# Two transformer blocks on one core: the order of ScalarE's work between the experts and the second block

## The chip, the cores and the metric

The program runs on one core of one Trainium2 chip. The metric is the device time of one execution in microseconds (us), the median over several runs; lower is better.

## What is computed

Two blocks over 256 tokens of 1024 channels. The first block ends in a mixture of 16 experts, and its output is normalised with a final gain. The second block normalises that again and multiplies it with `w_in` (1024 by 5640). Only the seam between the two matters here:

```python
def rms_norm(x, g):
    xf = x.astype(jnp.float32)
    y = xf * lax.rsqrt(jnp.mean(xf * xf, axis=-1, keepdims=True) + EPS)
    return (y * g.astype(jnp.float32)).astype(x.dtype)
...
        x = x + hier_moe(rmsnorm(x, norm2_g[l]), ...)
    return rmsnorm(x, final_norm_g)          # end of the first block
...
        h = rms_norm(x, norm_mix_g[layer])   # start of the second block
        z = h @ w_in[layer]
        y_a = hgrn2_mixer(z[..., OFF_HG_Q:OFF_HG_F], z[..., OFF_HG_F:OFF_HG_I], ...)
```

## The kernel before, in words

**Numbers in two parts.** Every product of large matrices is made from three products of rounded halves: each operand is split into a high part (rounded to fp32r) and a low part (what the rounding left). ScalarE writes the high part, VectorE subtracts it from the source for the low part, and TensorE (PE) adds high·high, high·low and low·high into one PSUM bank.

**Weights.** They come in 147 chunks of at most 1 MB. SyncE loads them in a fixed order into four `raw` buffers (RAW = 4, L449), each load behind the low part of the chunk four places earlier (`w_ready`). `ahead(i)` splits all chunks up to number i + 2 (SPL = 3 pairs of `w_hi`, `w_lo` buffers): ScalarE's copy is L537, VectorE's subtraction L1759. A split of chunk j waits until PE has used chunk j - 3 (`w_used`). The chunks in question are the last expert's down projection and `HGQF[0]` to `HGQF[3]`, 256 columns each of the second block's `w_in`; behind them come the chunks `TOK2`.

**The order of work** is written out by hand for each engine, as one stream of instructions per engine with semaphores between them. There is no planner: what stands ahead in an engine's stream runs ahead.

**The seam.** The norms of both blocks are not waited for. PE turns the raw `x_tok` (tokens on partitions) to channels on partitions in two halves (`turn_half(2, 0)` and `turn_half(2, 1)`, L1068, eight 128x128 transposes each, into banks 4, 5 and 6, 7); `high` (L547, ScalarE) and `low` (L1769, VectorE) scale each of the eight 128-channel slices k = 0 to 7 by the product of both gains (`gain_mix`) and split it into `h_hi` and `h_lo`. The roots of the mean squares are multiplied in behind the product: `squares(2, c)` (L569, ScalarE) sums squares of half c of x, L596 those of x times the final gain (`xg`, L1807, VectorE), VectorE works out the means from L1818 on, ScalarE takes the root (L599), and PE spreads the reciprocals over all partitions with `root_rows(7, 1)` (L1076), which stands behind `HGQF[2]` in PE's stream. VectorE copies that out (L1800) and scales each bank with it (L2356).

PE's stream at the seam: the last expert's products and the sum over experts (L1537 to L1546), `turn_half(2, 0)`, `HGQF[0]` for k = 0 to 3 (24 matmuls at L1026, L1028, L1029), `turn_half(2, 1)`, `HGQF[1]` for k = 0 to 3, `HGQF[0]` and `HGQF[1]` for k = 4 to 7, `HGQF[2]`, the root rows, `HGQF[3]`. The matmuls of `HGQF[0]` wait for `h_lo` with `wait_h` (semaphore `s_h`, one more for each slice): before slice k they want k + 1 slices, but never fewer than two. The other chunks wait for their own weights only.

ScalarE's stream at the seam is `final_and_mix` (from L584). A first activation (`primed`, one element) at L586 is there to bring the table of the square root in ahead of its use. VectorE's stream is its own `final_and_mix` (from L1803): both halves of the experts' sum are added to `x_tok` (L2251), then `low` for k = 0 to 3, the low part of `HGQF[1]`, `xg`, `low` for k = 4 to 7, the low part of `HGQF[2]`, and the means.

Of the kernel before, what the change touches and what calls it, by code (L numbers as in the profile page):

```python
# [69 lines left out]
def two_block_program(nc, x, positions, norm1_g, w_in, b_gate, conv_w, a_log, dt_bias, a_norm_g,  # L70
# [7 lines left out]
    with ctx:  # L78
# [3 lines left out]
        def sem(name):  # L82
            return ctx.enter_context(nc.semaphore(name))
# [110 lines left out]
        def bank(b, n=1):  # L194
            return ps[:, 512 * b:512 * (b + n)]
# [26 lines left out]
        def split3(ap, a):  # L222
            return ap.rearrange("p (a b) -> p a b", a=a)

        def split4(ap, a, b):
# [95 lines left out]
        gain_mix = small[:, 456:464]  # L321
# [11 lines left out]
        s_sq, s_ms, s_rt_n, s_xn, s_xt, s_hhi, s_h = (sem(n) for n in (  # L333
            "squares_summed", "mean_square", "root", "x_normed", "x_transposed", "h_high", "h_ready"))
# [186 lines left out]
        def _(act):  # L521
# [7 lines left out]
            def ahead(i, end=N_CH):  # L529

                while split_at[0] < min(i + SPL, end):
                    j = split_at[0]
                    _, kt, n = chunks[j]
                    act.wait_ge(w_in_sem[j % RAW], 16 * (j // RAW + 1))
                    if j >= SPL:
                        act.wait_ge(w_used, j - SPL + 1)
                    act.activation(w_hi[:, j % SPL, 0:kt * n], raw[:, j % RAW, 0:kt * n],  # L537
                                   ACT.Copy).then_inc(w_high, 1)
                    split_at[0] += 1

            def high(turn, gains, bs=range(4)):

                for b in bs:
                    act.wait_ge(s_xt, 4 * turn + b + 1)
                    for k in (2 * b, 2 * b + 1):
                        src = bank(TURN_BANK[turn][b] if turn else b)
                        act.activation(h_hi[:, k, :], split3(src, 2)[:, k % 2, :], ACT.Copy,  # L547
                                       scale=gains[:, k:k + 1]).then_inc(s_hhi, 1)
# [15 lines left out]
            def squares(turn, c):  # L564

                cols = slice(512 * c, 512 * c + 512)
                act.wait_ge(s_x_half, 2 * (turn - 1) + c + 1)
                for t in range(NT):
                    act.activation(junk[:, t, cols], x_tok[:, t, cols], ACT.Square,  # L569
                                   accum_out=ssq4[:, c, t:t + 1]).then_inc(s_sq, 1)  # L570
# [12 lines left out]

            def final_and_mix():  # L584

                act.activation(primed, ones[:, 0:1], ACT.Sqrt)  # L586
                squares(2, 0)
                high(2, gain_mix, (0, 1))
                squares(2, 1)
                ahead(HGQF[0])  # L590
                high(2, gain_mix, (2, 3))
                for c in range(2):
                    cols = slice(512 * c, 512 * c + 512)
                    act.wait_ge(s_xg, c + 1)
                    for t in range(NT):
                        act.activation(junk2[:, t, cols], xg[:, t, cols], ACT.Square,  # L596
                                       accum_out=ssg4[:, c, t:t + 1]).then_inc(s_sq, 1)
                act.wait_ge(s_ms, 4)
                act.activation(rms4, rms4, ACT.Sqrt).then_inc(s_rt_n, 2)  # L599
# [306 lines left out]


            final_and_mix()
            for c in range(4):
                ahead(HGQF[min(c + 1, 3)])  # L910
# [96 lines left out]
        def _(pe):  # L1007
# [6 lines left out]
            def weights_still(i, outs, a_hi, a_lo, turn=None, ks=None, first=0, last=True):  # L1014


                hi, lo = chunk(i)
                kt = chunks[i][1]
                whole = ks is None
                ks = range(kt) if whole else ks  # L1020
                for c, o in enumerate(outs):
                    cols = slice(P * (first + c), P * (first + c) + P)
                    for k in ks:
                        if turn is not None and c == 0:
                            wait_h(turn, k)
                        pe.matmul(o, hi[:, k, cols], a_hi[:, k, :],  # L1026
                                  start=(k == 0 and (whole or c == 0)), stop=False)
                        pe.matmul(o, hi[:, k, cols], a_lo[:, k, :], start=False, stop=False)  # L1028
                        last_mm = pe.matmul(o, lo[:, k, cols], a_hi[:, k, :], start=False,  # L1029
                                            stop=(k == kt - 1 and (whole or c == len(outs) - 1)))  # L1030
                if last and ks[-1] == kt - 1:
                    last_mm.then_inc(w_used, 1)

            def weights_move(i, outs, a_hi, a_lo, first, end, turn=None, k0=0, sig=None):

                hi, lo = chunk(i)
                kt, n = chunks[i][1:]
                for (t, c), o in outs.items():
                    tok = slice(P * t, P * t + P)
                    cols = slice(512 * c, min(n, 512 * c + 512))  # L1040
                    for k in range(kt):
                        if turn is not None and t == 0:
                            wait_h(turn, k0 + k)
                        pe.matmul(o, a_hi[:, k, tok], hi[:, k, cols], start=(first and k == 0), stop=False)  # L1044
                        pe.matmul(o, a_hi[:, k, tok], lo[:, k, cols], start=False, stop=False)  # L1045
                        last_mm = pe.matmul(o, a_lo[:, k, tok], hi[:, k, cols], start=False,  # L1046
                                            stop=(end and k == kt - 1))
                return last_mm if sig is False else last_mm.then_inc(w_used if sig is None else sig, 1)
# [29 lines left out]

            def wait_h(turn, k):

                pe.wait_ge(s_h, 8 * turn + max(k + 1, 2))

            pe.wait_ge(s_const, 1)
            pe.wait_ge(s_rows, 144)
# [352 lines left out]
            def small_cols(b, cols, ks, turn=None):  # L1437

                o = bank(b)[0:cols.stop - cols.start, 256:512]
                for k in ks:  # L1440
                    if turn is not None:
                        wait_h(turn, k)
                    pe.matmul(o, rt_hi[:, k, cols], h_hi[:, k, :], start=(k == 0), stop=False)
                    pe.matmul(o, rt_hi[:, k, cols], h_lo[:, k, :], start=False, stop=False)
                    m = pe.matmul(o, rt_lo[:, k, cols], h_hi[:, k, :], start=False, stop=(k == KD - 1))
                if ks[-1] == KD - 1:
                    m.then_inc(s_cols_ps, 1)
# [178 lines left out]
            for n in range(len(LEVELS) + 1):  # L1626
# [9 lines left out]
                b, k = 1 + n // 2, n % 2  # L1636
# [91 lines left out]
            for c in range(2):  # L1728
                outs = {(t, 0): bank(2 * c + t) for t in range(NT)}
                turn = 4 if c == 0 else None  # L1730
# [778 lines left out]
```

## Time and profile before

| | us |
|---|---|
| median of 3 runs | 929.11 |
| lowest and highest of the 3 | 927.48, 929.55 |
| the profiled execution, its own time | 929.7 |
| its span in the profile | 928.0 |

How to read it: the profile is of one execution, and all times of instructions are counted from the start of its span. The execution's own time is 1.7 us more than the span. PE is the engine that is busy nearly throughout; ScalarE (ACT) and VectorE (DVE) feed it. A wait in brackets in a timeline is idle time of the engine ahead of the instruction, and what ended it.

### The profile page before, as it was taken

The page shows a single profiled execution, that of the slowest core. Times are in us where ns is not written, and L with a number is a line of the kernel's source. Part 1 is how long each engine was busy: PE and PEld are TensorE (multiplying, and loading weights), DVE is VectorE, ACT ScalarE, POOL GpSimd, SP SyncE. Part 2 cuts the span into 40 slices and gives each one's busy share as a digit, 9 for nine tenths or more (in the row PEclk, how much of TensorE's full clock was granted, in tenths as well). Part 3 has the DMA queues.
Part 4 walks back from the last instruction along what each step waited for, and adds up shares of the span by engine and source line. Part 5 has one row for each costly group of instructions (what it writes and reads, how often), then busy time and mean ns, then how long its engine had stood idle before and what let it go on. Part 6 is the DMA issues. An engine that isn't in the chain of part 4 may idle for free.

```text
span 928.0 us, 16498 instructions
## 1 busy us (share of the span) xinstructions
PE 882.8 (95%) x7197; PEld 814.8 (88%) x7197; DVE 629.2 (68%) x762; ACT 486.5 (52%) x585; POOL 44.5 (5%) x66
## 2 busy tenths in 40 slices
PE   5999998998997999999989899989999999999998
PEld 3998898998876999999979788989989999999986
DVE  4877568599746964569876887795476655455464
ACT  5448633466444753457764744655545444333363
POOL 6000051000000000000000000121000000000000
PEclk9999999999997999999999999999999999999999
DMA  7655410242204985469964455342444565655521
GB/s 232 219 167 178 136 49 4 92 137 92 92 0 186 364 312 193 176 238 360 361 216 146 157 170 158 97 138 91 170 155 155 195 209 191 207 175 189 182 91 45
DMA packets 87310, 156.01 MB, mean 168 GB/s; under 512 B 6092, under 2 KB 59717, under 8 KB 83270
## 3 DMA queue, kind: packets, MB, share of 16 engines
q1 hardware_dynamic: 86486, 154.64, 49.0%
q8 instruction: 56, 0.92, 0.4%
q10 hardware_dynamic: 752, 0.33, 0.1%
q14 instruction: 16, 0.13, 0.0%
HBM read 153.90 MB, written 1.05 MB: 167 GB/s over the span
## 4 chain that ended last, share of the span: by engine, by line
PE 78%; DVE 14%; ACT 5%; issue 2%; DMA 0%; POOL 0%; ACTq 0%; DVEq 0%; POOLq 0%
PE ps L1026 9%; PE ps L1029 9%; PE ps L1028 9%; PE ps L1044 7%; PE ps L1046 7%; PE ps L1045 7%; DVE w_lo L1759 5%; PE ps L1464 4%; PE ps L1465 4%; PE ps L1466 4%; PE ps L1242 3%; ACT w_hi L537 2%; PE ps L1537 2%; PE ps L1539 2%; PE ps L1538 2%
## 5 line engine op out<-in xcount | busy, mean ns | idle before, releaser
L1759 DVE TENSOR_TENSOR w_lo<-raw,w_hi 128x2048 fp32r<-128x2048 f32 (+2 forms) x147 | 334.5, 2281 | 142.8 <-ACT w_hi L537 141.7
L537 ACT ACTIVATE w_hi<-raw 128x2048 fp32r<-128x2048 f32 (+2 forms) x147 | 277.8, 1893 | 75.7 <-PE ps L1046 27.4
L1026 PE MATMUL ps<-h_hi,w_hi 128*128 128x256 f32 x768 | 220.2, 287 | 7.7 <-DVE h_lo L1769 3.7
L1028 PE MATMUL ps<-h_lo,w_hi 128*128 128x256 f32 x768 | 218.0, 284 | 0.0
L1029 PE MATMUL ps<-h_hi,w_lo 128*128 128x256 f32 x768 | 218.0, 284 | 0.0
L1026 PEld LDWEIGHTS ps<-h_hi,w_hi 128*128 128x128 f32 x768 | 148.1, 193 | 8.7 <-issue 6.1
L1028 PEld LDWEIGHTS ps<-h_lo,w_hi 128*128 128x128 f32 x768 | 148.1, 193 | 1.7 <-issue 1.4
L1029 PEld LDWEIGHTS ps<-h_hi,w_lo 128*128 128x128 f32 x768 | 148.0, 193 | 0.0
L1044 PE MATMUL ps<-w_hi,h_hi 128*128 128x512 f32 (+1 forms) x240 | 94.6, 394 | 0.5 <-DVE h_lo L2149 0.5
L1045 PE MATMUL ps<-w_lo,h_hi 128*128 128x512 f32 (+1 forms) x240 | 93.3, 389 | 0.0
L1046 PE MATMUL ps<-w_hi,h_lo 128*128 128x512 f32 (+1 forms) x240 | 93.3, 389 | 0.0
L1464 PE MATMUL ps<-w_hi,arena_rounded 128*128 128x256 f32 x320 | 91.6, 286 | 0.7 <-DVE w_lo L1759 0.6
L1465 PE MATMUL ps<-w_lo,arena_rounded 128*128 128x256 f32 x320 | 89.9, 281 | 0.0
L1466 PE MATMUL ps<-w_hi,arena_rounded 128*128 128x256 f32 x320 | 89.9, 281 | 0.0
L1464 PEld LDWEIGHTS ps<-w_hi,arena_rounded 128*128 128x128 f32 x320 | 60.3, 188 | 1.8 <-DVE w_lo L1759 1.1
L1465 PEld LDWEIGHTS ps<-w_lo,arena_rounded 128*128 128x128 f32 x320 | 60.3, 188 | 0.7
L1466 PEld LDWEIGHTS ps<-w_hi,arena_rounded 128*128 128x128 f32 x320 | 60.3, 188 | 0.0
L1044 PEld LDWEIGHTS ps<-w_hi,h_hi 128*128 128x128 f32 x240 | 45.5, 190 | 8.8 <-DVE h_lo L2149 0.7
L1046 PEld LDWEIGHTS ps<-w_hi,h_lo 128*128 128x128 f32 x240 | 45.5, 190 | 8.7
L1045 PEld LDWEIGHTS ps<-w_lo,h_hi 128*128 128x128 f32 x240 | 45.6, 190 | 8.1
L517 POOL TENSOR_TENSOR arena<-arena 128x512 f32<-128x512 f32 x8 | 14.9, 1859 | 497.9 <-ACT arena L652 497.8
L1044 PE MATMUL ps<-w_hi,o_hi 128*128 128x512 f32 x96 | 37.8, 394 | 0.3 <-DVE o_lo L2184 0.3
(433 smaller groups left out, 1366.0 us busy)
## 6 DMA issues: line engine op xcount, KB each, us to landing
raw<-in_w_in SPq DMA_DIRECT2D x36, 1024.0 KB, 5.2
raw<-in_w_exp_up SPq DMA_DIRECT2D x16, 1024.0 KB, 4.9
raw<-in_w_exp_down SPq DMA_DIRECT2D x16, 1024.0 KB, 5.0
raw<-in_w_exp_gate SPq DMA_DIRECT2D x15, 1024.0 KB, 4.9
raw<-in_w_ffn_gate SPq DMA_DIRECT2D x11, 1024.0 KB, 5.4
raw<-in_w_ffn_up SPq DMA_DIRECT2D x11, 1024.0 KB, 5.3
raw<-in_w_ffn_down SPq DMA_DIRECT2D x11, 1024.0 KB, 5.0
raw<-in_w_out SPq DMA_DIRECT2D x8, 1024.0 KB, 5.1
```

Of the source, the lines that this page charges most:

```text
L537: act.activation(w_hi[:, j % SPL, 0:kt * n], raw[:, j % RAW, 0:kt * n], ACT.Copy).then_inc(w_high, 1)
L1026: pe.matmul(o, hi[:, k, cols], a_hi[:, k, :], start=(k == 0 and (whole or c == 0)), stop=False)
L1028: pe.matmul(o, hi[:, k, cols], a_lo[:, k, :], start=False, stop=False)
L1029: last_mm = pe.matmul(o, lo[:, k, cols], a_hi[:, k, :], start=False, stop=(k == kt - 1 and (whole or c == len(outs) - 1)))
L1044: pe.matmul(o, a_hi[:, k, tok], hi[:, k, cols], start=(first and k == 0), stop=False)
L1045: pe.matmul(o, a_hi[:, k, tok], lo[:, k, cols], start=False, stop=False)
L1046: last_mm = pe.matmul(o, a_lo[:, k, tok], hi[:, k, cols], start=False, stop=(end and k == kt - 1))
L1242: m = pe.matmul(by_head(o, rows_c, h), left[rows_c, t, h, :], right(rows_c, h), start=True, stop=True)
L1464: pe.matmul(o, xs_hi[:, k, slots], hi[:, w_k, :], start=(k == 0), stop=False)
L1465: pe.matmul(o, xs_hi[:, k, slots], lo[:, w_k, :], start=False, stop=False)
L1466: last_mm = pe.matmul(o, xs_lo[:, k, slots], hi[:, w_k, :], start=False, stop=(k == KD - 1))
L1759: dve.tensor_tensor(w_lo[:, j % SPL, 0:kt * n], raw[:, j % RAW, 0:kt * n], w_hi[:, j % SPL, 0:kt * n].bitcast(F32), sub).then_inc(w_ready, 1)
```

## The change

In ScalarE's stream, the high parts of x's first half (k = 0 to 3) are put at the front, ahead of the squares of the first half and of the small activation with its table load. The squares of the second half follow the table load as before. The high parts of the second half (k = 4 to 7) come ahead of the split of the next chunk (`HGQF[2]`), where they stood behind it. In PE's stream, the matmuls of turn 2 wait for one slice ahead of slice 0, where they waited for two. Nothing is computed otherwise or elsewhere.

```diff
             def final_and_mix():
 
+                high(2, gain_mix, (0, 1))
+                squares(2, 0)
                 act.activation(primed, ones[:, 0:1], ACT.Sqrt)
-                squares(2, 0)
-                high(2, gain_mix, (0, 1))
                 squares(2, 1)
+                high(2, gain_mix, (2, 3))
                 ahead(HGQF[0])
-                high(2, gain_mix, (2, 3))
                 for c in range(2):
                     cols = slice(512 * c, 512 * c + 512)
                     act.wait_ge(s_xg, c + 1)
...
             def wait_h(turn, k):
 
-                pe.wait_ge(s_h, 8 * turn + max(k + 1, 2))
+                pe.wait_ge(s_h, 8 * turn + max(k + 1, 2 - (turn == 2)))
```

ScalarE's stream at the seam, from behind the last split of the expert stage (the high part of `HGQF[1]`) to the squares of `xg`. Before:

```order
L586 ACT_TABLE_LOAD
L586 ACTIVATE small<-ones 128x1
L569 ACTIVATE arena,small<-x_tok 128x512 [waits x_half_ready]
L569 ACTIVATE arena,small<-x_tok 128x512
L547 ACTIVATE h_hi<-ps,small 128x256 [waits x_transposed]
L547 ACTIVATE h_hi<-ps,small 128x256
...
L569 ACTIVATE arena,small<-x_tok 128x512 [waits x_half_ready]
...
L537 ACTIVATE w_hi<-raw 128x2048 [waits w_used,chunk_loaded_1]
L547 ACTIVATE h_hi<-ps,small 128x256 [waits x_transposed]
...
L596 ACTIVATE arena,small<-arena 128x512 [waits x_times_gain_ready]
```

The same stretch of ScalarE's stream after the change:

```order
L547 ACTIVATE h_hi<-ps,small 128x256 [waits x_transposed]
L547 ACTIVATE h_hi<-ps,small 128x256
...
L569 ACTIVATE arena,small<-x_tok 128x512 [waits x_half_ready]
...
L588 ACT_TABLE_LOAD
L588 ACTIVATE small<-ones 128x1
L569 ACTIVATE arena,small<-x_tok 128x512 [waits x_half_ready]
...
L547 ACTIVATE h_hi<-ps,small 128x256 [waits x_transposed]
...
L537 ACTIVATE w_hi<-raw 128x2048 [waits w_used,chunk_loaded_1]
L596 ACTIVATE arena,small<-arena 128x512 [waits x_times_gain_ready]
```

The first four high parts moved ahead of one table load, one small activation and two squares; the last four moved ahead of the split L537. There is one table load in either stretch. The streams of VectorE, PE, GpSimd and SyncE keep their rows.

PE's stream from the end of the experts (L1546) into `HGQF[0]`, with the same rows before and after:

```order
L1546 MATMUL ps<-arena_rounded 128x512 x3
L1068 MATMUL ps<-ident,x_tok 128x128 [waits x_half_ready]
L1068 MATMUL ps<-ident,x_tok 128x128 x7
L1026 MATMUL ps<-h_hi,w_hi 128x256 [waits h_ready,w_ready]
L1028 MATMUL ps<-h_lo,w_hi 128x256
L1029 MATMUL ps<-h_hi,w_lo 128x256
L1026 MATMUL ps<-h_hi,w_hi 128x256 [waits h_ready]
```

Nothing moved here. Each of the first four slices waits for `h_ready` ahead of its first matmul; the change lowers the count that the very first of these waits wants, from two slices to one.

## Rows read from the trace of the kernel before

**Rows 1.** The page: the span, and the chain that ended last by engine.
```profile
span 928.0 us, 16498 instructions
PE 78%; DVE 14%; ACT 5%; issue 2%; DMA 0%; POOL 0%; ACTq 0%; DVEq 0%; POOLq 0%
```

**Rows 2.** Busy times by stretch: PE, PEld, DVE, ACT, POOL, granted clock, DMA share, GB/s.
```profile
476.00:480.00 4.00, 3.67 (x18) 2.20 (x16) 3.18 (x4) 3.69 (x4) 0.00 (x0) 1.00 0.47 173
480.00:483.20 3.20, 0.00 (x0) 0.00 (x0) 1.05 (x4) 3.20 (x10) 0.00 (x0) 1.00 0.01 3
488.00:501.00 13.00, 13.00 (x110) 13.00 (x110) 9.39 (x20) 6.19 (x13) 0.00 (x0) 1.00 0.59 189
```

**Rows 3.** Timeline of PE at the seam: start, length, idle before and releaser.
```profile
478.80 1.09 PE L1068 MATMUL ps<-ident,x_tok 128*128 128x128 f32 x8
483.28 0.36 PE L1026 MATMUL ps<-h_hi,w_hi 128*128 128x256 f32 x1 [3.39 <-DVE h_lo L1769]
483.71 0.28 PE L1026 MATMUL ps<-h_hi,w_hi 128*128 128x256 f32 x1
486.23 1.03 PE L1068 MATMUL ps<-ident,x_tok 128*128 128x128 f32 x8
487.02 0.36 PE L1026 MATMUL ps<-h_hi,w_hi 128*128 128x256 f32 x1
```

**Rows 4.** The chain of waits across the seam: start, length, what.
```profile
476.78 1.91 ACT w_hi L537
478.70 1.28 ACT L586
480.00 0.20 ACT small L586
482.26 0.89 DVE h_lo L1769 x2
```

**Rows 5.** Timeline of ACT at the seam.
```profile
480.11 0.62 ACT L569 ACTIVATE arena<-x_tok 128x512 f32<-128x512 f32 x1
481.34 1.54 ACT L547 ACTIVATE h_hi<-ps,small 128x256 fp32r<-128x256 f32 x4
482.77 0.63 ACT L569 ACTIVATE arena<-x_tok 128x512 f32<-128x512 f32 x1
484.00 1.92 ACT L537 ACTIVATE w_hi<-raw 128x2048 fp32r<-128x2048 f32 x1
486.87 1.58 ACT L547 ACTIVATE h_hi<-ps,small 128x256 fp32r<-128x256 f32 x4 [0.95 <-PE ps L1068]
488.31 0.65 ACT L596 ACTIVATE arena<-arena 128x512 f32<-128x512 f32 x1
```

**Rows 6.** Timeline of DVE at the seam.
```profile
477.52 2.58 DVE L2251 TENSOR_TENSOR x_tok<-x_tok,ps 128x1024 f32<-128x1024 f32 x2
483.83 2.28 DVE L1759 TENSOR_TENSOR w_lo<-raw,w_hi 128x2048 fp32r<-128x2048 f32 x1
486.03 2.36 DVE L1807 TENSOR_TENSOR arena<-x_tok,rep 128x1024 f32<-128x1024 f32 x2
488.30 1.66 DVE L1769 SCALAR_TENSOR_TENSOR h_lo<-ps,small,h_hi 128x256 fp32r<-128x256 f32 x4
493.53 0.49 DVE L1794 TENSOR_SCALAR arena<-ident,small 128x128 f32<-128x128 f32 x2
```

**Rows 7.** All eight slices of h: length in ns, least, median, most.
```profile
L547 ACT ACTIVATE h_hi<-ps,small x8: 457/470/489, 481.3 to 488.0; 128x256 fp32r<-128x256 f32 x8
L1769 DVE SCALAR_TENSOR_TENSOR h_lo<-ps,small,h_hi x8: 477/478/484, 482.3 to 489.5; 128x256 fp32r<-128x256 f32 x8
```

**Rows 8.** The chain of waits behind the root rows, and PE's next wait.
```profile
501.65 0.46 PE ps L1076 x4
502.13 0.44 DVE arena L1800
523.93 2.02 PE L1634 MATMUL ps<-arena 128*128 128x128 f32 x16 [1.99 <-DVEq L2371]
```

## The prediction

> **What bounds the kernel now.** I read the page first. PE holds 78% of the chain that ended last in a span of 928.0 us [rows 1], so time is won only where PE stands still, or on the way to what it stands still for. Next the busy times by stretch: from 480.0 to 483.2 us PE did nothing, the DMA engines moved 3 GB/s, and ScalarE (ACT) was busy for all of the 3.20 us [rows 2]. The timeline of PE has this hole as one wait of 3.39 us, ended by VectorE's (DVE's) `h_lo`; behind it PE runs gapless to 501 us [rows 2, 3] and beyond, to its next wait at 523.93 [rows 8].
>
> The chain of waits says what the hole is made of: the split of `HGQF[1]` on ACT (476.78 to 478.69), the table load (1.28 us), the small activation, the two squares, `h_hi`, two slices of `h_lo`, the first matmul [rows 4]. Load, small activation and squares have nothing to do with `h_hi`; they only stand ahead of it in ACT's stream. The reader should see that the transposes, the true input of `h_hi`, began at 478.80 [rows 3], 2.54 us ahead of the `h_hi` at 481.34 [rows 5].
>
> The profiled execution took 929.7 us for a span of 928.0; the median is 929.11. I work in differences inside the span and take them off the median.
>
> **The start of `h_hi`.** What leaves ACT's path is the stretch from 478.70 to 481.34: load and small activation 1.41 us (478.70 to 480.11), squares 1.23 us (480.11 to 481.34) [rows 4, 5], together 2.64 us. Not all of it is won, since the transposes come last then. How long `h_hi` starts behind the first transpose is shown by the second half: ACT was idle there, PE began at 486.23 and `h_hi` at 486.87, so 0.64 us [rows 3, 5]. For the first half that gives 478.80 + 0.64 = 479.44, as ACT is free from 478.70. The eight transposes took 1.09 us there against 1.03 [rows 3], so 479.50 is the late end. **Gain 1.90 us** (1.84 at the late end).
>
> **DVE.** `h_lo` started 0.92 us behind `h_hi` (481.34, 482.26 [rows 4, 5]), so it would start at 480.36. DVE first has to finish the two sums into `x_tok`, 477.52 + 2.58 = 480.10 [rows 6]: 0.26 us to spare. It would then read two banks of PSUM while ACT reads a third, a pair that the trace does not show. The nearest rows: the eight `h_hi`, some beside DVE's reads of PSUM and some not, took 457 to 489 ns, the eight `h_lo` 477 to 484 [rows 7]. Four times 32 ns is 0.13 us at most, and I take 0.
>
> **The lowered wait.** Two `h_lo` span 0.89 us and one takes 0.48 [rows 4, 7], so one slice alone comes 0.41 us earlier. But DVE makes a slice in (1.66 - 0.48) / 3 = 0.39 us [rows 6], while PE uses up the first in 0.43 us (483.28 to 483.71) and each later one in (486.23 - 483.71) / 7 = 0.36 [rows 3]. PE now runs close behind DVE. With 0.14 us from the end of an `h_lo` (482.26 + 0.89 = 483.15) to the matmul (483.28) [rows 3, 4], slices 0 to 3 could start at 480.98, 481.38, 481.77, 482.16, and PE without waits would take them at 480.98, 481.41, 481.77, 482.13. Three waits that end in the last moment may each cost the 0.07 us by which a first slice is longer than a later one. So 0.41 less 0.03 to 0.25; I take 0.10, since only the waits of slices 2 and 3 should bite. **Gain 0.30 us.** Its bounds: 0.41 with no loss, 0 if PE has to start over for every slice.
>
> **Sum at the hole: 1.90 + 0.30 = 2.20 us**, bounds 1.7 and 2.3. About 1.2 us of idle time would remain of the 3.39.
>
> **What was covered and must stay covered.** From here all times are with the change.
> - `HGQF[1]`'s low part. DVE reached it 1.57 us behind its first `h_lo` (482.26, 483.83) and took 2.28 [rows 4, 6]: 481.93 to 484.21. PE wants it behind 24 matmuls and eight transposes, at 487.02 - 2.20 = 484.82 [rows 3]. 0.5 us to spare, including the step of 0.14.
> - The second half of `h_hi`, now behind squares and table load. ACT: four `h_hi` from 479.44 take 1.43 us (481.34 to 482.77), squares 1.23, load and small activation 1.41, squares 1.23 (482.77 to 484.00) [rows 5]: free at 484.74. The transposes, 2.20 earlier, start at 484.03, so their data are there at 484.67. DVE is busy with the low part and `xg` for 2.20 + 2.27 us (483.83, 486.03, 488.30 [rows 6]) until 486.40; slice 4 is ready at 486.40 + 0.48 + 0.14 = 487.02. PE wants it 24 matmuls (2.88 us) behind 484.82, at 487.70. 0.7 us to spare, and DVE, not ACT, sets it: ACT alone would allow 484.74 + 0.92 + 0.62 = 486.28.
> - `HGQF[2]`. ACT splits it from 484.74 + 1.44 = 486.18 on instead of 484.00 [rows 5], which is later in spite of everything else being earlier; it ends at 488.10, just behind DVE's arrival at 486.40 + 1.57 = 487.97. Its low part ends about 490.4, and PE wants it near 493.5 (four times 24 matmuls in 2.95, 2.88, 2.88 and 2.88 us and the eight transposes in 0.79, behind 480.98 and the 0.10 lost, come to 493.5). Cover 3 us. The load four chunks on goes out behind this low part, so it too is earlier than before.
> - The means and the root. The four squares of `xg` on ACT follow the split, at about 488.0 (before: 488.31 [rows 5]), so this branch gains only 0.3 us there and 1.3 us at the means, which waited for DVE before. The diagonal for the root rows stood at 493.53 + 0.49 [rows 6] and PE reads it at 501.65 [rows 8], at 499.45 with the change: 6.8 us of cover or so.
>
> **Behind the seam.** The root rows follow `HGQF[2]` on PE, and DVE copied them out at 502.13, at once behind PE [rows 8]; that chain of DVE and ACT steps leads to PE's wait at 523.93. Both PE and that chain hang on PE's own time at 501.65, so both move by the same 2.2 us. Where PE is idle later, DVE's or ACT's work released by PE ends it; the share of DMA in the chain is 0% [rows 1]. I count the 2.2 us through to the end.
>
> **A rule weighed.** Row first: the table load took 1.28 us and the small activation began at 480.00, 0.02 us behind the load's end [rows 4]. The Trainium skill ("ScalarE: Activation LUTs", section "What ACT_TABLE_LOAD costs") has 1.28 us for the load and a further drain of about 1.38 us for each switch, 2.66 in all. By that the load, which now stands between the two halves, would hold ACT to 486.12 and leave the second half of `h_hi` ready for PE at 487.66, with no more than 0.04 us of cover; the sum would still be 2.2. The trace speaks against the drain, as no gap follows the load, and I go by the trace.
>
> **The forecast.** 929.11 - 2.20 = **926.9 us** (927.5 by the profiled execution). Chance 0.80.
>
> **Rival A: PE falls back to DVE's pace.** The lowered wait returns nothing, or `HGQF[1]`'s low part slips by over 0.5 us because the sums into `x_tok` and `h_hi` slow each other. For: covers of 0.26 and 0.5 us are thin. Against: the lengths in [rows 7] hardly vary. Gain 1.7 us: 927.4. Chance 0.12.
>
> **Rival B: no change, the time is given back behind the seam.** Something not tied to PE would have to set the wait at 523.93 or a later one. For: the branch of the means moves by 1.3 us only. Against: its 6.8 us of cover, and the DMA's 0%. Or the change does not do what it says, if ACT's first `h_hi` waits anyway, as it would if the transposes were the late part; they began 2.54 us ahead. Time 929.1, chance 0.05.
>
> **Rival C: slower, by ACT between the halves.** One mechanism: the first half now runs under the old table, and if squares and copies needed another, each change of function would load again and delay the second half of `h_hi`. PE would stand at slice 4 of `HGQF[0]`. ACT has 487.70 - 486.28 = 1.42 us to spare, so one more load (1.30 us) costs nothing; the gain is gone when ACT is 1.42 + 2.20 = 3.6 us late, three loads; it is 0.2% slower at 5.5 us. With five more loads, 6.5 us late: 929.11 - 2.20 + 6.5 - 1.42 = 932.0. For: the order of functions did change. Against: ACT's stream shows one load in this stretch before and one after. Chance 0.03.
>
> **How the numbers follow.** About 0.2% (1.86 us) is what a measurement of this kernel can tell from no change, and the three runs before spread over 2.07 us (927.48 to 929.55). The sum's own bounds are 1.7 to 2.3 us, so 926.8 to 927.4; a median of a few runs may fall 0.9 us to either side, which gives 925.9 to 928.3. I set the range from 925.8 to 928.4. Rival A lies in it; B and C are left out with 0.08. The forecast's 2.2 us is only 0.34 us over the bound of 1.86. Under it I give faster by over 0.2% some 0.74 (0.59 of 0.80), under A 0.4 (0.05 of 0.12); the rest of both is within 0.2%, with B's part. Faster 0.64, same 0.33, slower 0.03.
>
> **What would show it right or wrong.** In the changed profile: the first `h_hi` near 479.4; `h_lo` at 480.4; PE's first matmul of `HGQF[0]` near 481.0 and its idle time near 1.2 us in place of 3.39; no new wait of PE at `HGQF[1]` (484.8), at slice 4 (487.7) or at `HGQF[2]`; the table load near 482.1, once; the root rows near 499.4 and PE's next waited-for matmul near 521.7; the span near 925.8. The prediction is wrong if `h_lo` starts at 480.4 and PE does not follow, if a wait of over 0.3 us appears between 484 and 500, or if the root rows are 2 us early and the end is not.

## The result and the profile after

| | before | changed |
|---|---|---|
| median of 19 runs each, us | 927.23 | 924.49 |
| lowest and highest | 926.3, 933.7 | 922.9, 928.48 |
| the profiled execution, its own time | 929.7 | 923.62 |
| its span | 928.0 | 921.6 |

The ratio of the changed kernel's time to before's is 0.9968, with a 95% interval of 0.9955 to 0.9981: 3.0 us less, between 1.8 and 4.2. The changed kernel is faster, by over 0.2% but for the very edge of the interval (0.19%). The forecast of 926.9 us (range 925.8 to 928.4) lies above the measured 924.49. Two things have to be told apart: what the change took off (forecast 2.2 us), and what it was taken off from (929.11, the median of three runs; over 19 runs it is 927.23). The interval of 1.8 to 4.2 us holds the forecast 2.2 too, so the times alone do not show that the change took off more. The quickest runs differ by more, 926.3 and 922.9 us, which is 3.4 us.

The page of the changed kernel, the span and the chain by engine:

```profile
span 921.6 us, 16498 instructions
PE 79%; DVE 14%; ACT 3%; issue 2%; DMA 0%; POOL 0%; ACTq 0%; DVEq 0%; POOLq 0%
```

ACT's share of the chain is 3% where it was 5%, but a second profile of before (e1, below) has 4% with no edit at all; that is too coarse for a gain of 2 us, so the seam itself has to be read. PE's timeline there (start, length, idle before and releaser) answers to [rows 3]:

```profile
474.73 1.09 PE L1068 MATMUL ps<-ident,x_tok 128*128 128x128 f32 x8
476.99 0.36 PE L1026 MATMUL ps<-h_hi,w_hi 128*128 128x256 f32 x1 [1.17 <-DVE h_lo L1769]
477.42 0.28 PE L1026 MATMUL ps<-h_hi,w_hi 128*128 128x256 f32 x1
479.96 1.04 PE L1068 MATMUL ps<-ident,x_tok 128*128 128x128 f32 x8
480.76 0.36 PE L1026 MATMUL ps<-h_hi,w_hi 128*128 128x256 f32 x1
```

The first transpose of the seam comes at 474.73 where it was at 478.80, 4.07 us earlier, and no instruction ahead of it was moved. So every length below is counted from that transpose, which I call T. The first matmul of `HGQF[0]` is at T + 2.26 where it was at T + 4.48: 2.22 us won. The wait is 1.17 us in place of 3.39. ACT and DVE, the counterpart of [rows 5, 6]:

```profile
475.42 1.57 ACT L547 ACTIVATE h_hi<-ps,small 128x256 fp32r<-128x256 f32 x4 [0.82 <-PE ps L1068]
476.86 0.65 ACT L569 ACTIVATE arena<-x_tok 128x512 f32<-128x512 f32 x1
478.23 1.28 ACT L588 ACT_TABLE_LOAD   x1
479.63 0.62 ACT L569 ACTIVATE arena<-x_tok 128x512 f32<-128x512 f32 x1
480.86 1.54 ACT L547 ACTIVATE h_hi<-ps,small 128x256 fp32r<-128x256 f32 x4
482.28 1.92 ACT L537 ACTIVATE w_hi<-raw 128x2048 fp32r<-128x2048 f32 x1
```

```profile
476.36 1.66 DVE L1769 SCALAR_TENSOR_TENSOR h_lo<-ps,small,h_hi 128x256 fp32r<-128x256 f32 x4 [0.31 <-ACT h_hi L547]
477.94 2.28 DVE L1759 TENSOR_TENSOR w_lo<-raw,w_hi 128x2048 fp32r<-128x2048 f32 x1
480.13 2.35 DVE L1807 TENSOR_TENSOR arena<-x_tok,rep 128x1024 f32<-128x1024 f32 x2
482.40 1.65 DVE L1769 SCALAR_TENSOR_TENSOR h_lo<-ps,small,h_hi 128x256 fp32r<-128x256 f32 x4
```

What to see: `h_hi` starts at T + 0.69 with ACT idle ahead of it, so the transposes are what it waits for now; the table load stands between the halves, and the high parts of the second half start at T + 6.13 right behind the squares, without idle time. DVE reaches slice 4 at T + 7.67, and PE takes it without a wait. The chain of waits behind the root rows, the counterpart of [rows 8]:

```profile
495.40 0.46 PE ps L1076 x4
495.88 0.43 DVE arena L1800
```

```profile
517.65 2.02 PE L1634 MATMUL ps<-arena 128*128 128x128 f32 x16 [1.97 <-DVEq L2371]
```

From T that is 20.67, 21.15 and 42.92 us, before 22.85, 23.33 and 45.13. The end of the span is at T + 446.9, before T + 449.2. The gain made at the hole is still there at each of them: 2.2, 2.2, 2.2 and 2.3 us.

That leaves 4.07 us of the 6.4 between the two spans ahead of T, and the difference between 2.2 us in the profile and 3.0 in the runs. The experiments had to settle both, besides the steps of the prediction.

### The profile page after: what moved, and what is told of

Same layout as the page of the kernel before. It is cut to its first block, busy times and chain, and to the rows that moved or that the text cites. A ratio compares the mean times of both kernels' runs of the same rounds, so it can differ in the third digit from the quotient of the medians.

```text
span 921.6 us, 16498 instructions
## 1 busy us (share of the span) xinstructions
PE 878.9 (95%) x7197; PEld 812.8 (88%) x7197; DVE 629.1 (68%) x762; ACT 485.8 (53%) x585; POOL 44.4 (5%) x66
## 4 chain that ended last, share of the span: by engine, by line
PE 79%; DVE 14%; ACT 3%; issue 2%; DMA 0%; POOL 0%; ACTq 0%; DVEq 0%; POOLq 0%
PE ps L1026 9%; PE ps L1029 9%; PE ps L1028 9%; PE ps L1044 7%; PE ps L1045 7%; PE ps L1046 7%; DVE w_lo L1759 5%; PE ps L1464 4%; PE ps L1465 4%; PE ps L1466 4%; PE ps L1242 3%; PE ps L1537 2%; PE ps L1539 2%; PE ps L1538 2%; ACT w_hi L537 2%
## 5 line engine op out<-in xcount | busy, mean ns | idle before, releaser
L537 ACT ACTIVATE w_hi<-raw 128x2048 fp32r<-128x2048 f32 (+2 forms) x147 | 277.6, 1892 | 76.1 <-PE ps L1046 27.5
```

## The experiments

All lengths are from T, read in PE's timeline. There the root rows start 0.16 us earlier than in the chain of waits that the expectations quote: 22.69 in place of 22.85 before, 20.51 in place of 20.67 with the change. So where an expectation names a stretch to the root rows, 0.16 has to be taken off.

| kernel | first matmul | PE's waits to the root rows | root rows | end of span | lower clock behind a wait |
|---|---|---|---|---|---|
| before, first profile | 4.48 | 3.39 | 22.69 | 449.2 | none |
| e1 before | 4.46 | 3.37 | 24.13 | 450.6 | at the seam |
| e13 before | 4.46 | 3.36 | 24.16 | 450.6 | at the seam |
| e14 before | 4.46 | 3.37 | 24.19 | 450.6 | at the seam |
| changed, first profile | 2.26 | 1.17 | 20.51 | 446.9 | none |
| e2 changed | 2.26 | 1.17 | 20.50 | 447.3 | near 521.6 us |
| e15 changed | 2.26 | 1.17 | 20.52 | 447.0 | none |
| e16 changed | 2.27 | 1.17 | 20.51 | 446.9 | none |
| e3 order only | 2.66 | 1.56 | 20.87 | 447.3 | none |
| e4 count only | 4.06 | 2.97 | 23.76 | 450.2 | at the seam |
| e5 split first | 2.27 | 1.17, 0.27 | 21.04 | 447.5 | none |
| e6 one more switch | 2.26 | 1.17 | 20.74 | 447.5 | near 521.7 us |
| e7 three more switches | 2.27 | 1.17, 2.97 | 25.22 | 451.6 | behind the second |
| e8 high products first | 1.31 | 0.22, 0.26 | 20.05 | 446.5 | none |
| e9 before, hole filled | 4.46 | 0.74 | 22.67 | 449.5 | near 519.9 us |
| e10 changed, later hole filled | 2.27 | 1.17 | 20.50 | 447.0 | none |
| e11 high products first, all | 1.31 | 0.22 | 19.51 | 446.0 | none |
| e12 e11 and e10 | 1.32 | 0.22 | 19.51 | 446.0 | none |

**Both kernels again (e1, e2).** No edit.

> The kernel before, once more, for a second profile. Measured from the first transpose of the seam (L1068, first half of turn 2) to the start of the root rows (L1076) the first profile has 22.85 us, from that transpose to the end of the span 449.2 us. Theory (the 4.07 us that the changed kernel's profile is ahead already at that transpose come from the granted clock's stretches at half level near 20 to 35 us and 280 to 300 us, not from the change): both lengths come back within 0.1 us and 0.5 us, while the transpose's own time (478.80) moves by up to 4 us with the stretches at half level. Rival (the change reaches upstream, through the placing of code or loads): the transpose stays at 478.8 within 0.5 us in every run of the kernel before.

> The changed kernel once more. Theory: 20.67 us from the first transpose of the seam to the root rows and 446.9 us to the end, as in its first profile, so 2.2 us less than before at both; the transpose's own time anywhere from 474 to 479. Its 19 times fall in two groups (922.9 to 924.7 and 927.0 to 928.5), so a median over five rounds may be 1 to 5 us below that of before. Rival (the change reaches upstream): the transpose comes at 474.7 again, 4 us ahead of every run of before.

T fell at 474.21 in this profile of before, with no change in the kernel, and at 478.14 in this one of the changed kernel: the two had changed places. With e13 to e16 T is 478.80, 474.21, 478.72 and 475.60 us in four profiles of before, and 474.73, 478.14, 474.51 and 474.96 in four of the changed kernel. So the 4.07 us ahead of T are scatter between executions, and the rival that the change reaches upstream is out: either kernel has been seen with T near 474 and near 478 us. The length from T, though, did not come back in e1: 24.13 us to the root rows, 1.4 us more than expected, behind the very same wait. The busy times of that execution by stretch (PE, PEld, DVE, ACT, POOL, granted clock, DMA share, GB/s) say why:

```profile
475.30:478.60 3.30, 0.00 (x1) 0.00 (x0) 1.16 (x4) 3.29 (x11) 0.00 (x0) 1.00 0.01 2
478.60:482.00 3.40, 3.33 (x15) 3.36 (x16) 3.40 (x4) 2.69 (x5) 0.00 (x0) 0.50 0.01 2
482.00:486.00 4.00, 4.00 (x36) 4.00 (x36) 3.19 (x6) 2.29 (x7) 0.00 (x0) 1.00 0.77 262
```

and PE's timeline in it:

```profile
478.67 0.55 PE L1026 MATMUL ps<-h_hi,w_hi 128*128 128x256 f32 x1 [3.37 <-DVE h_lo L1769]
479.45 0.41 PE L1026 MATMUL ps<-h_hi,w_hi 128*128 128x256 f32 x1
480.09 0.41 PE L1026 MATMUL ps<-h_hi,w_hi 128*128 128x256 f32 x1
480.73 0.41 PE L1026 MATMUL ps<-h_hi,w_hi 128*128 128x256 f32 x1
...
482.00 0.28 PE L1026 MATMUL ps<-h_hi,w_hi 128*128 128x256 f32 x1
```

PE stood still for 3.37 us, and the granted clock was 0.50 in the stretch behind it, the lower of its two levels (1.2 in place of 2.4 GHz): a slice took 0.64 us where it takes 0.36, until 482.00. The changed kernel's stretch behind its 1.17 us wait, to set beside it:

```profile
475.90:477.00 1.10, 0.01 (x1) 0.04 (x1) 0.79 (x3) 1.10 (x4) 0.00 (x0) 1.00 0.00 0
477.00:481.00 4.00, 4.00 (x34) 4.00 (x35) 4.00 (x5) 3.97 (x11) 0.00 (x0) 1.00 0.01 2
```

The Trainium skill ("TensorE: Matmul & The Clock Gate", section "HAM oscillation — how this bites in real kernels") has it that a kernel pays for a long gap of the tensor engine a second time, since the work behind the gap then runs at the lower clock. By that rule e1's rows are what a hole costs, and the first profile of before, with 1.00 on both sides of the same hole [rows 2], is the exception. The profiles of this case agree with it in three of four of before; the fourth had the same hole and paid once.

The timings of e1 and e2, with 12 runs each: ratios to before of 0.9996 (0.9977 to 1.0014) and 0.9960 (0.9937 to 0.9984). The 35 runs of before taken beside them have a median of 930.51 us, where the first 19 had 927.23 and two later sets of 15 and 33 had 927.58 and 927.75. The level of one and the same kernel moves by 3 us from one set of runs to the next (the three later sets come from three different chips), so a time says something only beside the runs of before in its own set.

**The two parts apart (e3, e4).** e3 keeps ScalarE's new order and takes the old count:

```diff
-                pe.wait_ge(s_h, 8 * turn + max(k + 1, 2 - (turn == 2)))
+                pe.wait_ge(s_h, 8 * turn + max(k + 1, 2))
```

> ScalarE's new order with the old count of two slices at the first wait. Prediction's step for the order alone: 1.90 us (1.84 at the late end), so PE's wait at the seam falls from 3.39 to about 1.5 us and the stretch from first transpose to root rows is 20.9 to 21.0 us. Rival (the order gives less, since h_hi waits for the transposes longer than 0.64 us, and the lowered count gives the rest): stretch above 21.2 us.

```profile
476.34 0.36 PE L1026 MATMUL ps<-h_hi,w_hi 128*128 128x256 f32 x1 [1.56 <-DVE h_lo L1769]
```

The wait is 1.56 us and the stretch 20.87 us: the order alone gives 22.69 - 20.87 = 1.82 us, for 1.90 (1.84 at the late end) of the prediction. The rival is out. Its ratio to before is 0.9948 (0.9927 to 0.9968), and the interval overlaps e2's; the timing does not rank the two.

e4 keeps before's order, with the new count:

```diff
-                pe.wait_ge(s_h, 8 * turn + max(k + 1, 2))
+                pe.wait_ge(s_h, 8 * turn + max(k + 1, 2 - (turn == 2)))
```

> The old order of ScalarE with the lowered count. Prediction's step for the count: 0.41 us less 0.03 to 0.25, taken as 0.30, so first matmul 0.41 us earlier behind the first transpose (4.07 us in place of 4.48) and a stretch to the root rows of 22.5 to 22.6 us in place of 22.85. Rival (PE falls back to VectorE's pace and nothing is left): first matmul earlier by 0.41 us, stretch 22.85.

The first matmul is 0.41 us earlier behind T, as expected. The stretch to the root rows is 23.76 us, not 22.4: the clock was low behind the wait of 2.97 us in this execution. Against e1, which had the same, it is 24.13 - 23.76 = 0.37 us; against before's undisturbed profile nothing can be said. A clean value for the count comes from the changed kernel: 20.87 (e3) - 20.51 = 0.36 us, where I took 0.30 from a span of 0 to 0.41. Rival A, PE falling back to DVE's pace, is out for this part. By the runs, e4 is at 0.9979 (0.9959 to 0.9998) of before.

**The covers (e5 to e7).** A cover is the time by which a thing is ready ahead of when it is wanted. Each of these three was executed once only. e5 puts the split of `HGQF[2]` back ahead of the second half's high parts:

```diff
                 squares(2, 1)
-                high(2, gain_mix, (2, 3))
                 ahead(HGQF[0])
+                high(2, gain_mix, (2, 3))
```

> The change, but the split of the chunk HGQF[2] stays ahead of the second half's high parts. By the prediction's covers ScalarE is free of the second squares 5.94 us behind the first transpose, then splits for 1.83 us, so slice 4 of h_lo is ready at 7.77 + 0.92 + 0.62 = 9.31 us behind the transpose, and PE comes for it at 8.90: a new wait of PE of 0.4 us at slice 4 of HGQF[0], stretch to the root rows 21.1 us in place of 20.67. Rival (that half of the change is idle, VectorE sets slice 4 anyway): no wait, 20.67 us.

```profile
483.72 0.35 PE L1026 MATMUL ps<-h_hi,w_hi 128*128 128x256 f32 x1 [0.27 <-DVE h_lo L1769]
```

There is the new wait on `h_lo`, at slice 4 of `HGQF[0]`. It is listed with 0.27 us, which counts from the end of the matmul before. Counted from start to start, slice 4 comes at T + 9.42 where the changed kernel has T + 8.98: 0.44 us late, for an expected 0.4. The root rows are at 21.04 us, 0.53 later; the other 0.1 us lies in slices 4 to 7, which take 0.43, 0.35, 0.37 and 0.39 us where slices follow at 0.36. So this part of the change gives nothing by itself but keeps a quarter of what the first part won.

e6 and e7 put one and three more one-element activations of another table between the halves, each of which brings a table load; their results are used by nothing. e7:

```diff
                 squares(2, 0)
+                act.activation(small[:, 504:505], ones[:, 0:1], ACT.Exp)
+                act.activation(small[:, 505:506], ones[:, 0:1], ACT.Sqrt)
+                act.activation(small[:, 511:512], ones[:, 0:1], ACT.Exp)
                 act.activation(primed, ones[:, 0:1], ACT.Sqrt)
```

> The change with one more switch of ScalarE's table between the halves (a one-element Exp ahead of the one-element Sqrt, which then loads again; one load and one small activation more, 1.41 us by the rows). Cover theory: ScalarE has 1.42 us to spare ahead of slice 4, so the stretch stays at 20.7 (at most 20.8) us, with no wait of PE. Rival (each switch costs 2.66 us with its drain, as the page says): PE waits about 1.2 us or more at slice 4 and the stretch is 21.9 us or more.

> The change with three more switches between the halves, 4.23 us of ScalarE by the rows. Cover theory: 4.23 - 1.42 = 2.8 us of new wait of PE at slice 4, stretch 23.5 us, slower than before's 22.85. Drain rival: 3 x 2.66 + 0.3 - 1.42 = 6.9 us, stretch 27.5. Rival that the second half is not on the way: 20.7 us.

e6: 20.74 us, 0.23 later than without the load. No wait is listed, but slice 4's matmul starts 0.50 us behind the one before it (487.14 to 487.64) where slices follow at 0.36, so 0.14 us late; the other 0.1 us is again in slices 4 to 7. The squares of the second half start at T + 6.41 in place of T + 4.90, so ACT is 1.51 us later and its cover is 1.51 - 0.14 = 1.37 us, for a forecast 1.42. ACT in e7:

```profile
479.08 1.28 ACT L588 ACT_TABLE_LOAD   x1
480.38 0.20 ACT L588 ACTIVATE small<-ones 128x1 f32<-128x1 f32 x1
480.58 1.28 ACT L589 ACT_TABLE_LOAD   x1
481.88 0.20 ACT L589 ACTIVATE small<-ones 128x1 f32<-128x1 f32 x1
482.08 1.28 ACT L590 ACT_TABLE_LOAD   x1
```

A switch comes every 1.50 us, 1.28 for the load and 0.2 for the activation. The 2.66 us per switch of the Trainium skill ("ScalarE: Activation LUTs", section "What ACT_TABLE_LOAD costs") is not seen between these: the drain would have to stand between load and activation or behind it, and 0.02 us is all there is. The measurement decides, and PE bears it out: the drain rivals wanted root rows at 21.7 us or more in e6 and at 27.3 in e7. PE's wait at slice 4:

```profile
487.69 0.36 PE L1029 MATMUL ps<-h_hi,w_hi 128*128 128x256 f32 x1 [2.97 <-DVE h_lo L1772]
```

The wait is 2.97 us, for an expected 2.8. Counted by starts slice 4 is 3.14 us late (T + 12.12 for T + 8.98) and ACT 4.52 us (three times 1.50), which gives a cover of 1.38 us: the cover is right. But the stretch is 25.22 us, not 23.3. Taking 20.51 and 3.14 off leaves 1.57 us, and the busy times by stretch show the clock again:

```profile
480.00:487.60 7.60, 4.72 (x41) 4.52 (x39) 3.88 (x5) 7.54 (x16) 0.00 (x0) 1.00 0.41 138
487.60:491.00 3.40, 3.31 (x18) 3.34 (x19) 2.53 (x4) 3.40 (x7) 0.00 (x0) 0.62 0.02 5
```

Rival C, slower by ACT between the halves, is a real mechanism, with 1.50 us for each load and its activation where the prediction had 1.30, and the clock comes on top; the change did not set it off, as it has one load there.

**Is it the hole that brings the lower clock? (e9, e10)** e9 is the kernel before with useless transposes in the hole. The chain through ACT and DVE stays as it was, only PE's idle time goes:

```diff
             turn_half(2, 0)
+            for n in range(24):
+                pe.transpose(bank(3)[:, 0:P], x_tok[:, 0, 0:P], ident[:, :])
```

> The kernel before, with 24 transposes of x (128x128, their result goes to a bank that is overwritten later and is not used) put on PE into the hole at the seam, 2.6 us of work that is done before h_lo comes; the chain through ScalarE and VectorE is untouched. Clock theory (in part of its executions the kernel before pays, besides the 3.4 us of waiting, a stretch of 3.41 us at the lower clock behind that wait, 1.4 us of time, as in its second profile, and the changed kernel with its 1.2 us of waiting does not): the granted clock stays 1.00 behind the seam, the stretch from first transpose to the root rows is 22.7 us in every profile, and the median is up to 1.4 us below before's (ratio 0.9985 to 1.0). Rival (the lower clock in the second profile comes of the time since the last such stretch, not of the wait): a stretch at 0.5 behind the seam again, 24.1 us, when the first matmul of the program comes early (near 17 us).

PE and the clock around the seam in e9:

```profile
478.71 0.36 PE L1026 MATMUL ps<-h_hi,w_hi 128*128 128x256 f32 x1 [0.74 <-DVE h_lo L1771]
```

```profile
475.00:478.60 3.60, 2.96 (x28) 2.73 (x25) 1.47 (x4) 3.59 (x11) 0.00 (x0) 1.00 0.01 2
478.60:482.00 3.40, 3.29 (x28) 3.32 (x29) 3.40 (x4) 2.73 (x5) 0.00 (x0) 1.00 0.01 2
```

T was 474.25, within 0.04 us of e1's, the first matmul comes at T + 4.46 as in e1, and where e1 has 0.50 this has 1.00: 28 matmuls in the stretch from 478.6 to 482.0 in place of 15, root rows at 22.67 us, 1.46 less than in e1. The work done in the hole cost nothing, and the clock stayed up. One profile is thin, since one of the four of before had the clock up too. The times say more: the four quickest of e9's 12 runs took 925.23 to 925.58 us, and the quickest of the 33 runs of before beside them took 926.37. The difference of 1.1 us is what 1.46 less the 0.3 below would give. So the likely reading is that the filling took the lower clock away, and not chance. Later, behind the wait of 1.97 us near 519 us, this execution did have a lower clock, and with it 0.3 us of the gain went (449.5 to the end). Over all its runs, the ratio to before is 0.9989 (0.9976 to 1.0002), which does not exclude that nothing was won.

e10 is the changed kernel with 16 such transposes ahead of that later wait:

```diff
             pe.wait_ge(s_rrep, 1)
+            for n in range(16):
+                pe.transpose(bank(7)[:, 0:P], x_tok[:, 0, 0:P], ident[:, :])
```

> The change, with 16 transposes of x (result not used) on PE ahead of its wait near 517 to 523 us for the forget gate, 1.8 of that wait's 2.0 us. Clock theory: where the changed kernel's profile shows 3.41 us at the lower clock behind that wait (as in its second profile, from the span's 521.6 us), the filled one shows none; first transpose of the seam to the end 446.9 us in every profile (without the filling 446.9 or 447.3); median at most 0.4 us below the changed kernel's, too little for the timing to tell. Rival: lower clock there again.

The wait is down to 0.24 us and the clock stays up, but three of the four unfilled profiles of the changed kernel show no lower clock there either, so this one profile tells nothing. Ratio to before 0.998 (0.9965 to 0.9996). Inconclusive.

**Four more profiles (e13 to e16).** No edits; e13 and e14 are before, e15 and e16 the changed kernel.

> The kernel before, a third profile. Clock theory: if the second block's... the first matmul of the program (L1026) starts near 17 us, the granted clock is at its lower level for 3.41 us behind the seam's wait and first transpose to end is 450.6 us; if it starts near 20 us, the clock stays at 1.00 there and that length is 449.2 us. Rival: the lower clock at the seam comes with neither.

> As e13: a start near 17 us goes with 450.6 us from the seam's first transpose to the end, a start near 20 us with 449.2.

> The changed kernel, a third profile. Clock theory: never a lower clock right behind the seam's wait of 1.2 us; start near 17 us goes with 446.9 us from the seam's first transpose to the end, start near 20 us with 447.3 and a lower clock near 521 us.

> As e15: 446.9 us with a start near 17 us, 447.3 with one near 20 us, never a lower clock right behind the seam's wait.

A part of my theory fell here. I had tied the lower clock at the seam to executions whose first matmul starts near 17 us; in e13 and e14 it starts at 19.76 and 19.79 us, and both have the lower clock at the seam and 450.6 us to the end. What stands is the pairing with the wait itself: it came behind a wait of 2.97 us or more in five of six cases (the seam in four profiles of before and in e4, slice 4 in e7), and behind a wait of 1.6 us or less at the seam in none of the thirteen profiles that have one (four of the changed kernel, e3, e5 to e8 and e9 to e12). These are counts of profiles and not a test of lengths in between, and what decides in which executions it comes stays open.

**Less waiting still (e8, e11, e12).** What is left of the hole is `h_lo`. Of the three products of a slice only one needs it, so e8 lets PE begin with the other two:

```diff
+                for k in ks:
+                    pe.wait_ge(s_hhi, 16 + k + 1)
+                    for c, o in enumerate(outs):
+                        cols = slice(P * c, P * c + P)
+                        pe.matmul(o, hi[:, k, cols], h_hi[:, k, :], start=(k == 0 and c == 0), stop=False)
+                        pe.matmul(o, lo[:, k, cols], h_hi[:, k, :], start=False, stop=False)
+                for k in ks:
+                    pe.wait_ge(s_h, 16 + k + 1)
...
+                        pe.matmul(o, hi[:, k, cols], h_lo[:, k, :], start=False, stop=False)
...
-            weights_still(HGQF[0], first[0], h_hi, h_lo, 2, range(0, 4))
+            late_low_of_x(HGQF[0], first[0], range(0, 4))
```

> The change, and PE runs the products of slices 0 to 3 of HGQF[0] that need no low part of x first (16 of 24, each slice behind its h_hi), the eight with h_lo behind them. If what remains of PE's wait (1.17 us) is h_lo's share, PE starts 1.2 to 1.3 us behind the first transpose in place of 2.26 and ends this part 0.95 us earlier; but the low part of HGQF[1] then is late by 0.5 us, so a new wait of PE on w_lo of about 0.5 us and a net gain of 0.4 us: stretch to the root rows 20.2 to 20.3. Rival (VectorE's pace sets the end of the part anyway): 20.6.

The first matmul is at T + 1.31, the part ends 0.98 us earlier (the second transposes at T + 4.25 in place of 5.23), and then the next cover runs out: a wait on the low part of `HGQF[1]`, listed with 0.26 us. Counted by starts, that matmul is at T + 5.55 where 6.03 less 0.98 would be 5.05, so it is 0.50 us late, as expected. Root rows at 20.05 us, a gain of 0.46. Ratio to before 0.9963 (0.9949 to 0.9977).

e11 lets the first half of `HGQF[1]` do its two products without `w_lo` first as well, and has DVE make slices 4 to 7 ahead of the second half of `xg`:

```diff
-            weights_still(HGQF[1], first[1], h_hi, h_lo, None, range(0, 4))
+            late_low_of_w(HGQF[1], first[1], range(0, 4))
...
                 times_gain(0)
-                times_gain(1)
                 low(2, gain_mix, (2, 3))
+                times_gain(1)
```

> As e8, and the first half of HGQF[1] also runs its two products without w_lo first, and VectorE makes slices 4 to 7 of h_lo ahead of the second half of x times its gain. That removes the 0.26 us wait on w_lo that e8 showed and the one on slice 4 that would follow. Expected: no wait of PE between its first matmul and the root rows, stretch 0.9 us under the change's 20.5 us (timeline), 19.6 to 19.7 us; ratio to before 0.2% to 0.5% under 1. Rival (VectorE's pace holds PE somewhere else): 20.0 us.

> e11 and the filling of e10 together, the version that should beat both kernels. Stretch to the root rows 19.6 to 19.7 us, first transpose to the end about 446.0 us, no lower clock behind the wait for the forget gate, ratio to before about 0.996.

PE's first row of the seam in e11, with the wait that is left:

```profile
476.82 1.09 PE L1068 MATMUL ps<-ident,x_tok 128*128 128x128 f32 x8
478.13 0.36 PE L1617 MATMUL ps<-h_hi,w_hi 128*128 128x256 f32 x1 [0.22 <-ACT h_hi L547]
```

Both have the root rows at 19.51 us, 1.0 less than the changed kernel, and the end at T + 446.0, 0.9 less. By the runs, e11 is at 0.9962 (0.9946 to 0.9979) of before and e12 at 0.9972 (0.9958 to 0.9987). Both beat before; that they beat the changed kernel (0.9968) is shown by their stretches alone, since the timing cannot tell 0.9 us.

## Why the prediction was wrong, and where it was right

- **The start of `h_hi`** (gain 1.90 us): e3 measured 1.82. `h_hi` started at T + 0.69, near the late end of 0.70, where I took 0.64.
- **The lowered wait** (taken 0.30, bounds 0 and 0.41): 0.36 us. DVE's pace bites less than feared.
- **The sum at the hole** (2.20 us): 2.22 at the first matmul and 2.18 at the root rows, in profiles with the full clock on both sides.
- **The covers**: no new wait behind the seam. ACT's cover at slice 4 (1.42 us) was tested by e6 and e7, which give 1.37 and 1.38, and e5 made slice 4 late by 0.44 us for an expected 0.4. The 0.5 us of `HGQF[1]`'s low part was tested by e8, and came out as 0.48. DVE's 0.7 us at slice 4 is read only (slice 4 ready at T + 7.67 + 0.62, taken at T + 8.98), and the 3 us of `HGQF[2]` and the 6.8 us of the root rows were not tested: no wait was seen there. Rivals A and B did not happen, C did only where it was provoked, at 1.50 us for a load with its activation and not 1.30.
- **Carried to the end**: 2.2 to 2.3 us at the wait near 518 us and at the end. This held.
- **The step that failed, in the mechanism: the sum took the hole to cost its own length.** I read 1.00 for the granted clock on both sides of the hole [rows 2], and gave the clock no term, no bound and no rival. That was one execution. In three of four profiles before pays a further 1.4 us behind the hole (root rows at 24.13 to 24.19 in place of 22.69), and in e9, with the hole filled, it is not there (22.67). From the four profiles of each kernel, the mean length from T to the end is (449.2 + 3 x 450.6) / 4 = 450.25 us for before and (446.9 + 447.3 + 447.0 + 446.9) / 4 = 447.0 for the changed kernel: 3.2 us less, where the runs give 3.0 (1.8 to 4.2). This error alone would not have put the time outside the range: 929.11 less 3.2 is 925.9.
- **The step that failed, in the number: how the numbers follow.** This one alone puts the measured time outside the range. I took 2.2 us off 929.11, the median of three runs, and allowed 0.9 us either way for the median of a few. The median of 19 runs of the same kernel is 927.23, lower by 1.9. Even the right 3.0 us off 929.11 would have given 926.1, and 2.2 off 927.23 gives 925.0; the median accounts for 1.9 us of the way from 926.9 to 924.49. The other 0.5 us (the two medians of 19 differ by 2.7) goes the way of the clock, but is within the interval of the times, which do not show its cause. The scatter of T over 474.2 to 478.8 us in four profiles of one kernel shows how large the spread ahead of the seam is: the profiled execution and the three runs could not bound it to 0.9 us. Nor would more runs have done so, as the medians of before in four sets of 15 to 35 runs lie between 927.23 and 930.51. With such a level a forecast in microseconds needs a range of some 3 us for the level alone; the ratio is what can be forecast.

## What to carry to other kernels

Ask of every wait of the tensor engine what comes behind it: a hole of 3.4 us cost 3.4 us in one execution and 4.8 in three others, and shortening it under 1.6 us, or filling it with useless transposes, brought back the second part too wherever it was profiled. When a helper is moved past others on an in-order engine, work out for each thing it now delays who wants it next and by how much it is early (here 0.5, 0.7 and 3 us, and 1.42 for ACT). The two that were tested, 0.5 and 1.42, came true within 0.1 us once lateness was counted from start to start; they also tell when the next improvement will stop. Read a gain of 2 us from lengths counted from a common instruction ahead of the change, in several executions, and not from spans or medians, which scatter by more.

## What the runs showed of the hardware

- The granted clock at its lower level behind a wait of 2.97 to 3.39 us in five of six cases, and in none of thirteen behind waits of 0.22 to 1.56 us at the same place; 15 matmuls in place of 28 in 3.4 us.
- At the later wait of 1.97 us near 520 us it came in three profiles (e2, e6 and e9) and not in the 13 others with the same wait. In e2 the busy times by stretch there are:

```profile
521.50:525.00 3.50, 3.50 (x18) 3.31 (x17) 3.47 (x10) 3.11 (x5) 0.00 (x0) 0.54 0.00 0
```

  It cost 0.3 to 0.4 us, less than the 1.4 us at the seam, and what it depends on besides the length of the wait is open.
- Table switches in a row on ScalarE take 1.50 us each (e7), 1.28 for the load and 0.20 for the one-element activation, with 0.02 us between them.
- The first transpose of the seam comes anywhere from 473.7 to 478.8 us in 18 profiles in which nothing ahead of it differs.
